# Inverting the delta-rule matrices: 32x32 diagonal blocks by substitution on VectorE in place of five of seven doubling levels

**Profiler page.** One profiled execution on the slowest core, in us unless ns is written; L12 is line 12 of the kernel. 1 busy time (PEld: TensorE's weight loads), 2 busy tenths in 40 slices (PEclk: granted clock), 3 DMA queues, 4 the chain that ended last, 5 costly groups with the idle time before them and its releaser, 6 DMA issues. The chain is left out here.

```text
span 725.7 us, 7998 instructions; the slowest of 8 cores (721.3 to 725.7 us)
## 1 busy us (share of the span) xinstructions
PE 622.3 (86%) x3240; PEld 434.2 (60%) x3240; DVE 378.3 (52%) x602; ACT 184.6 (25%) x325; POOL 191.9 (26%) x156
## 2 busy tenths in 40 slices
PE   0698999999999996979995849999299989988886
PEld 0523655555565544535553839999199956856772
DVE  0812001311121557257555688989968865567761
ACT  3623104000120244533324720003000023413420
POOL 0000010230000013033300356672678583212200
PEclk9998999999999999899998869999679999999999
DMA  8999310011272111100000000000000002253000
GB/s 254 343 330 305 97 59 29 29 59 58 88 211 90 47 30 58 41 18 29 2 0 0 16 1 1 1 1 1 1 1 1 1 0 89 73 160 88 1 1 29
DMA packets 9732, 47.88 MB, mean 66 GB/s; under 512 B 1088, under 2 KB 1472, under 8 KB 8288
## 3 DMA queue, kind: packets, MB, share of 16 engines
q1 hardware_dynamic: 9696, 47.37, 20.8%
HBM read 44.22 MB, written 3.15 MB: 65 GB/s over the span
## 5 line engine op out<-in xcount | busy, mean ns | idle before, releaser
L646 PE MATMUL ps<-arena 128*128 128x512 f32 (+4 forms) x928 | 285.1, 465 | 4.1 <-DVE arena L1391 2.1
L646 PEld LDWEIGHTS ps<-arena 128*128 128x128 f32 x928 | 158.4, 193 | 122.4 <-issue 109.6
L1980 POOL TENSOR_TENSOR arena<-arena 128x512 f32<-128x512 f32 x42 | 57.0, 1370 | 35.2 <-DVE arena L1733 28.9
L1609 DVE SCALAR_TENSOR_TENSOR arena<-arena,cols 128x1312 f32<-128x1312 f32 (+1 forms) x48 | 61.9, 1290 | 1.7
L844 PE MATMUL ps<-arena 128*128 128x128 f32 x336 | 45.0, 294 | 1.8 <-POOL arena L1980 1.8
L844 PEld LDWEIGHTS ps<-arena 128*128 128x128 f32 x336 | 42.9, 208 | 3.3 <-POOL arena L1980 3.3
L861 PE MATMUL ps<-arena 128*128 128x128 f32 x336 | 44.2, 276 | 0.0
L854 PE MATMUL ps<-arena 128*128 128x128 f32 x312 | 42.9, 281 | 0.0
L861 PEld LDWEIGHTS ps<-arena 128*128 128x128 f32 x336 | 40.9, 193 | 0.2 <-DVE arena L1726 0.2
L1459 DVE TENSOR_TENSOR arena<-ps,arena 128x512 f32<-128x512 f32 (+1 forms) x6 | 3.3, 557 | 70.1 <-PE ps L722 70.0
L854 PEld LDWEIGHTS ps<-arena 128*128 128x128 f32 x312 | 38.8, 195 | 0.8 <-DVE arena L1726 0.7
(11 more groups left out here) (257 smaller groups left out, 883.0 us busy)
## 6 DMA issues: line engine op xcount, KB each, us to landing
arena<-in_w_in SPq DMA_DIRECT2D x30, 512.0 KB, 4.1
arena<-in_ada_w SPq DMA_DIRECT2D x6, 2048.0 KB, 23.8
arena<-in_x SPq DMA_DIRECT2D x9, 512.0 KB, 10.0
arena<-in_w_out SPq DMA_DIRECT2D x8, 512.0 KB, 6.9
dk_spill<-arena SPq DMA_DIRECT2D x1, 1280.0 KB, 10.2
dv_spill<-arena SPq DMA_DIRECT2D x1, 1280.0 KB, 12.8
arena<-dk_spill SPq DMA_DIRECT2D x1, 1280.0 KB, 6.8
arena<-dv_spill SPq DMA_DIRECT2D x1, 1280.0 KB, 7.2
```

What stands on the lines that cost most here:

```text
L646: last = nc.tensor.matmul(ps[:, 3 * parity + bank, at:at + w], w_ring[:, i % W_RING, k * P:(k + 1) * P], hT[:, k, s:s + w], start=(k == 0) ...
L1609: op = V.scalar_tensor_tensor(out=dst[:, 0:n], in0=src[:, j:j + n], scalar=wj, in1=dst[:, 0:n], op0=ALU.mult, op1=ALU.add)
L1980: G.tensor_tensor(b["M"], b["P"], mask, ALU.mult).then_inc(sm["m_done"], 1)
```

**Starting point.**

| | before |
|---|---|
| median of 3 runs | 744.95 us |
| lowest, highest run | 744.2, 797.69 us |
| profiled execution, span of its slowest core | 725.7 us |
| spans of the 8 cores in it | 721.3 to 725.7 us |
| PE busy, share of the span | 622.3 us, 86% |
| DVE busy | 378.3 us, 52% |
| ACT busy | 184.6 us, 25% |
| POOL busy | 191.9 us, 26% |

**Reference program.**

```python
gam = cumsum(g)                                   # log decay within the chunk
dec = where(i >= j, exp(gam_i - gam_j), 0)
a_mat = where(i > j, (beta * k) @ k.T * dec, 0)   # strictly lower
t_mat = triangular_solve(eye + a_mat, eye)        # its inverse
u, w = t_mat @ (v * beta), t_mat @ (k * beta * exp(gam))
v_new = u - w @ s                                 # then chunk by chunk, state s
o = q_dec @ s + (q @ k.T * dec) @ v_new
s = s * g_last + k_dec.T @ v_new
```

**Modification.** Levels 1 to 16 are dropped, and two remain (block sizes 32 and 64). All seven jobs' matrices are built first, in a pipeline with two sets of PSUM banks and buffers. After each, ScalarE copies the four 32x32 diagonal blocks of its four matrices into `blocks`; a 32x32 transposition on VectorE then puts one whole block on each partition (28 matrices x 4 blocks on 112 of 128 partitions). VectorE inverts the lower and the upper triangle of all of them in 31 steps of four instructions each, and two transpositions and four copies each on VectorE and ScalarE put the blocks into `Q_all` and `P_all`. Row values come from a transposition of a broadcast column on TensorE, without ScalarE's copy before it. Inverses and work buffers have new places. The core's own rows of `x` are loaded after the tenth update of the state, to another address. `matrix(q)` holds the former products of keys by weights.

```diff
-LEVELS = [1 << i for i in range(7)]
+BLK = 32
+LEVELS = [32, 64]
...
-        def inv_buf(b):
-            return {"gbc": view(b, 8, P), "M": view(b, H, P), "N": view(b + 2, H, P), "tmp": view(b, H, P),
-                    "At": view(b + 4, H, P), "E": view(b + 6, 8, P), "P": view(b + 6, H, P), "X": view(b + 8, H, P)}
-
-        iv = [[inv_buf(b) for b in (0, 10, 20, 30)], [inv_buf(b) for b in (0, 10, 41)]]
-
-        EARLY = [0, 1, 2]
+        At_all = view(0, NJ * H, P)
+        P_all = view(14, NJ * H, P)
+        Q_all = view(115, NJ * H, P)
+        E_ring = [view(28, 2 * H, P), view(32, 2 * H, P)]
+        tmp_ring = [view(36, H, P), view(38, H, P)]
+
...
+        SQ = BLK * BLK
+        blocks = view(40, BLK, BLK)
+        A_blk = view(44, BLK, BLK)
+        T_blk = view(48, BLK, BLK)
+        step_lo, step_up = view(52, 256), view(139, 256)
+        Q_blk = view(40, BLK, BLK)
+        P_blk = view(28, BLK, BLK)
+        N_BLK = 2 * 2 * (BLK - 1)
+
+        def slot_buf(m, n, x):
+            return {"M": view(m, H, P), "N": view(n, H, P), "X": view(x, H, P)}
+
+        slot = [slot_buf(b, b + 2, b + 4) for b in (28, 34, 40, 46)]
+        iv = [slot, [slot[0], slot[1], slot_buf(177, 179, 141)]]
+
+        EARLY = [0, 1]
+        N_LEV = len(LEVELS)
...
-        x_buf = view(131, D)
+        x_buf = view(83, D)
...
-            sp.dma_start(x_buf, xv[OWN]).then_inc(sm["x2_in"], 16)
...
+            sp.wait_ge(sm["ds_mm"], N_CTX + 6)
+            sp.dma_start(x_buf, xv[OWN]).then_inc(sm["x2_in"], 16)
...
+            def row_values(q):
+                pe.wait_ge(sm["gt_d"], GT_ALL)
+                if q < 2:
                     pe.wait_ge(sm["evac_done"], NG - 1)
                     pe.wait_ge(sm["halo_done"], NG - 1)
+                else:
+                    pe.wait_ge(sm["ex_done"], total(n_ex, q - 1))
+                for d, (c, g0) in enumerate(lanes_of(q)):
                     for h in range(H):
+                        last = tr(ps[:, 4 * (q % 2) + d, h * P:(h + 1) * P],
+                                  rowv[:, c, g0 + h:g0 + h + 1].broadcast_to([P, P]), ident)
+                last.then_inc(sm["gb_mm"], 1)
...
+            for q in range(NJ):
+                if q not in EARLY:
+                    row_values(q)
+                key_products(q)
...
-                for lev in range(6):
+                for lev in range(N_LEV):
...
+            def take_blocks(q):
+                act.wait_ge(sm["at_done"], total(n_at, q + 1))
+                if q == 0:
+                    act.wait_ge(sm["cleared"], 1)
+                for d in range(P // BLK):
+                    rows = slice(d * BLK, (d + 1) * BLK)
+                    op = A(blocks[rows, :, H * q:H * q + H].rearrange("p i h -> p h i"),
+                           At_of(q)[rows, :, d * BLK:(d + 1) * BLK], ACT.Copy)
+                op.then_inc(sm["blk_in"], 1)
+
+            for q in range(NJ):
+                act.wait_ge(sm["ex_done"], total(n_ex, q + 1))
+                E = E_of(q)[:, 0:n_ex(q), :]
+                A(E, E, ACT.Exp).then_inc(sm["e_done"], 1)
+                if weighed_by_act(q):
+                    act.wait_ge(sm["e_done"], q + 1)
+                    if q >= 2:
+                        act.wait_ge(sm["at_done"], total(n_at, q - 1))
+                    for d, to, (c, g0) in weighed(q):
+                        for h in range(H):
+                            op = A(to[:, h, :], E_of(q)[:, 4 * d + h, :], ACT.Copy,
+                                   scale=colb[:, c, g0 + h:g0 + h + 1])
+                    op.then_inc(sm["act_w"], 1)
+                if q > 0:
+                    take_blocks(q - 1)
+            take_blocks(NJ - 1)
+            act.wait_ge(sm["q_blk_done"], 1)
+            act.wait_ge(sm["cleared"], 3)
+            for d in range(P // BLK):
+                rows = slice(d * BLK, (d + 1) * BLK)
+                A(Q_all[rows, :, d * BLK:(d + 1) * BLK],
+                  Q_blk[rows, :, 0:NJ * H].rearrange("p i m -> p m i"), ACT.Copy).then_inc(sm["q_placed"], 1)
...
+            def invert_blocks():
+                dve.wait_ge(sm["blk_in"], NJ)
+                V.transpose(A_blk, blocks).then_inc(sm["blk_step"], 1)
+                dve.wait_ge(sm["cleared"], 3)
+                for j in range(BLK - 1):
+                    lo, up = slice(j + 1, BLK), slice(0, BLK - 1 - j)
+                    to_j, from_j = slice(0, j + 1), slice(BLK - 1 - j, BLK)
+                    n, w = BLK - 1 - j, j + 1
+                    f_lo = step_lo[:, 0:n * w].rearrange("p (a b) -> p a b", b=w)
+                    f_up = step_up[:, 0:n * w].rearrange("p (a b) -> p a b", b=w)
+                    done = 1 + 4 * j
+                    dve.wait_ge(sm["blk_step"], max(done - 1, 1))
+                    V.tensor_tensor(f_lo, A_blk[:, lo, j:j + 1].broadcast_to([P, n, w]),
+                                    T_blk[:, j:j + 1, to_j].broadcast_to([P, n, w]), ALU.mult
+                                    ).then_inc(sm["blk_step"], 1)
+                    dve.wait_ge(sm["blk_step"], done)
+                    V.tensor_tensor(f_up, A_blk[:, up, BLK - 1 - j:BLK - j].broadcast_to([P, n, w]),
+                                    T_blk[:, BLK - 1 - j:BLK - j, from_j].broadcast_to([P, n, w]), ALU.mult
+                                    ).then_inc(sm["blk_step"], 1)
+                    dve.wait_ge(sm["blk_step"], done + 1)
+                    V.tensor_tensor(T_blk[:, lo, to_j], T_blk[:, lo, to_j], f_lo, ALU.subtract
+                                    ).then_inc(sm["blk_step"], 1)
+                    dve.wait_ge(sm["blk_step"], done + 2)
+                    V.tensor_tensor(T_blk[:, up, from_j], T_blk[:, up, from_j], f_up, ALU.subtract
+                                    ).then_inc(sm["blk_step"], 1)
+                dve.wait_ge(sm["blk_step"], 1 + N_BLK)
+                V.transpose(Q_blk, T_blk).then_inc(sm["q_blk_done"], 1)
+                V.transpose(P_blk, T_blk.rearrange("p i j -> p j i")).then_inc(sm["p_blk_done"], 1)
+                dve.wait_ge(sm["p_blk_done"], 1)
+                for d in range(P // BLK):
+                    rows = slice(d * BLK, (d + 1) * BLK)
+                    V.tensor_copy(P_all[rows, :, d * BLK:(d + 1) * BLK],
+                                  P_blk[rows, :, 0:NJ * H].rearrange("p j m -> p m j")).then_inc(sm["p_placed"], 1)
+            for q in range(1, NJ):
+                exponents(q)
+                matrix(q - 1)
+            matrix(NJ - 1)
+            invert_blocks()
...
-                    Qc = h3(q_of(q))
...
-                    V.tensor_tensor(Qc, b["At"], heads(cst("sib1")), ALU.mult).then_inc(sm["q_step"], 1)
-                    dve.wait_ge(sm["q_step"], 2 * q + 1)
-                    V.tensor_tensor(Qc, heads(ident), Qc, ALU.subtract).then_inc(sm["q_step"], 1)
...
+            def clear(what):
+                if what == 0:
+                    pool.wait_ge(sm["in_mm"], NG - 1)
+                    G.memset(blocks[:, :, NJ * H:BLK], 0.0).then_inc(sm["cleared"], 1)
+                if what == 2:
+                    G.memset(P_all, 0.0)
+                    G.memset(T_blk, 0.0).then_inc(sm["cleared"], 1)
+                    pool.wait_ge(sm["cleared"], 2)
+                    G.memset(T_blk.rearrange("p a b -> p (a b)")[:, 0:SQ:BLK + 1], 1.0)
+                if what == 4:
+                    pool.wait_ge(sm["aux_read"], len(AUX))
+                    G.memset(Q_all, 0.0).then_inc(sm["cleared"], 1)
```

More of the change, by code:

```diff
@@ L77 @@
 CONSTS = ["ident", "triu", "tril", "ones", "swap"]
-MASKS = ["neg_f", "neg_b"] + [f"sib{b}" for b in LEVELS] + [f"alt{b}" for b in LEVELS[1:]]
+MASKS = ["neg_f", "neg_b"] + [f"{kind}{b}" for kind in ("sib", "alt") for b in LEVELS]
 def segments(n):
@@ L221, in hybrid_block, with U_of @@
         QKo = view(135, 2, H * P)
+        U_PLACE = [job[-1] for job in JOBS] + [job[1] for job in JOBS if len(job) == 3]
+        def U_of(c):
+            return U_all[:, U_PLACE.index(c), :]
         def lanes_of(q):
@@ L241, in weighed_by_act @@
         def weighed_by_act(q):
-            return any(q in group[1::2] for group in INVERSES)
+            return q % 2 == 1
         def n_w(q):
@@ L264, in n_ua, with At_of, P_of, E_of @@
             return n_um(q) // 2
-        def inv_buf(b):
-            return {"gbc": view(b, 8, P), "M": view(b, H, P), "N": view(b + 2, H, P), "tmp": view(b, H, P),
-                    "At": view(b + 4, H, P), "E": view(b + 6, 8, P), "P": view(b + 6, H, P), "X": view(b + 8, H, P)}
-        iv = [[inv_buf(b) for b in (0, 10, 20, 30)], [inv_buf(b) for b in (0, 10, 41)]]
-        EARLY = [0, 1, 2]
+        At_all = view(0, NJ * H, P)
[3 more added lines that the diff above has]
+        tmp_ring = [view(36, H, P), view(38, H, P)]
+        def At_of(q):
+            return At_all[:, H * q:H * q + H, :]
+        def P_of(q):
+            return P_all[:, H * q:H * q + H, :]
+        def E_of(q):
+            return E_ring[q % 2]
+        def tmp_of(q):
```

(113 more changed lines are left out.)

110 lines of the change are left out of this document (20 added, 90 removed).

**Outcome.** New time over old: 0.9409, so faster.

| | before | after |
|---|---|---|
| median | 744.58 us | 700.63 us |
| lowest, highest run | 744.16, 797.69 us | 698.53, 700.91 us |
| ratio, 95% interval | | 0.9409, 0.9391 to 0.9427 |
| span, slowest core | 725.7 us | 699.1 us |
| PE, DVE, ACT, POOL busy | 622.3, 378.3, 184.6, 191.9 us | 554.9, 329.8, 192.0, 138.6 us |

The kernel is 44 us faster.

A forecast was written before the change was run, and what follows sets the result against it. The prediction held 172 us of building and inverting to lie on the path, with TensorE full in the levels. Its terms, 81 + 3 - 45, gave 39 us, less 5 us for waits: 711 us, range 699 to 728 us.

The forecast's parts named there:

- 28 pieces go, 2.9 us each, 81 us: In the doubling levels, where TensorE is full: 28 of 42 pieces (a job and level) go, 81 us less.
- The substitution stands alone and takes 31 us: Block inversion on VectorE, TensorE idle: 124 instructions of 0.25 us each add 31 us, waits for results covered by overlap.
- Building in one pipeline changes nothing, the first exponents come 3 us earlier: Building: seven jobs take 42 us, a 10 us gap stays, no change; without ScalarE's copies exponents start 3 us earlier.
- Gathering, transposing and placing take 10 us: Around the substitution: three transpositions add 4 us, gathering the last blocks 2 us, placing the inverses 4 us.
- TensorE's start at half clock costs 4 us: At the start of the levels after the substitution: TensorE begins at half clock, adding 4 us.
- 5 us more are lost to waits on GpSimd's clears: In the building pipeline: waits on GpSimd's clears take 5 us off the gain.
- Behind the inverses nothing changes: After the last update of the inverses: the prediction had no term for a change in time there.
- The late load of x hides: Load of the own rows of x, moved later: the last chunk and the projection hide it, no time added.
- The way to a slower kernel, 0.65 us per substitution instruction: In the substitution: narrow rows, broadcasts and semaphores make it 80 us, the whole 760 us; chance of slower 0.03.

**Why the prediction was right, and which of its terms were off.**

The main cause of the measured gain is that the doubling of the inverses is cut from six levels to two. Of 42 pieces (one job of four matrices, one level) 28 go, and nothing could run beside them since every later step waits for the last inverse. With the two levels alone, and the four small ones left out, the kernel before took 645.2 and 646.8 us where it had taken 728.3 us at the same clock: 79.3 us less inside the stretch of the inverses, 2.8 us a piece, and 3 us less behind it.

In runs at full clock the account is, step by step: kernel before 728.3 us; with two levels only, about 646 us (minus 82); all seven jobs built in one pipeline, 643.2 us (minus 3); blocks gathered, transposed and placed, 652.9 us (plus 9.7); 31 substitution steps, 684.4 us (plus 31.5). That is 43.9 us less, and the compared medians, with some or all cores at the lower grant of the clock, differ by the same: 744.58 to 700.63 us. By place in the traces at full clock, the 44 us are 2.7 us up to the first exponents, 38.3 us from there to the last update of the inverses, and 2.9 us behind it. The last of these is the clock's: cores whose grant fell in a pause behind the inverses took 146.9 us to the end, the others 144.0 us, in one and the same kernel. The two small steps of the account, 3 and 9.7 us, are therefore known to some 3 us only.

- **28 pieces go, 2.9 us each, 81 us.** Right: 79.3 us in the stretch itself. The price was the time of the levels divided by their 42 pieces, and it held because the levels ran at an even pace: TensorE was busy 95 to 100% of them at full clock. VectorE was busy 75 to 100%, and no run tells which of the two set the pace.
- **The substitution stands alone and takes 31 us.** Right: 31.5 us, in the trace (457.07 to 488.53 us) and by leaving the steps out (684.4 to 652.9 us). The figure came from how far apart small VectorE instructions start, not from how long each is listed: 256 elements last 0.42 us but start 0.33 us apart. That waiting for the result two instructions back would be covered held at 256 elements. At 31 elements the instructions started 0.12 us apart, where 0.09 us would follow from the forecast; over all steps the difference is about 1 us.
- **Building in one pipeline changes nothing, the first exponents come 3 us earlier.** Near. The first exponents came 2.7 us earlier (medians of the cores at full clock, 403.7 and 401.0 us). The pipeline needs 37 us where 42 us were expected. But the kernel before also spent more on building than the 51 us that were read: 29.4 + 27.4 = 56.8 us to the two groups' first masked products (VectorE's first instruction on a product of the levels), for 37.1 + 4.0 + 13.6 = 54.7 us after, 2 us less. The gap between the groups, put at 10 us, took 13.6 us: the late inverses are masked on VectorE and added on GpSimd, and only then come the second group's masks.
- **Gathering, transposing and placing take 10 us.** Right: 9.7 us by leaving them out, 10.2 us in the trace. Three transpositions took 4.4 us for 4. The last gathering took 1.7 us for 2, but VectorE waited only 0.57 us for it, and the copies into place, put at 4 us, ended 7 us after they began, with a transposition beside their first 2 us.
- **TensorE's start at half clock costs 4 us.** Too much: the kernel before pays for such starts too, in both of its groups, and the two levels left take 23.6 + 17.1 us in the changed kernel for 20.3 + 17.9 us in the kernel before with two levels. Only the 2.5 us between them are added.
- **5 us more are lost to waits on GpSimd's clears.** This is the term that was mis-sized most: it was nothing. In the profile of the kernel after, GpSimd was done with its two long clears 2.67 and 2.26 us before ScalarE had the next job ready for it, and VectorE's first step had no wait ahead of it.
- **Behind the inverses nothing changes.** The prediction had no term there, and 2.9 us came, by the clock as said above. That part of the gain is luck; what decides whether the grant falls in that pause, no run shows.
- **The late load of x hides.** Right: the kernel before with this part alone took 728.23 us at full clock against 728.0 to 728.8 us.
- **The way to a slower kernel, 0.65 us per substitution instruction.** It did not come: narrow rows and broadcasts had hardly a price, the longest instruction started 0.34 us after the one ahead.

So the predicted 711 us lay 10 us above the measured 700.6 us: 5 us for clears that cost nothing, 3 us behind the inverses for which there was no term, and 1.5 to 2 us each for the start at half clock and for building, less some 2 us by which the pieces gave less and the steps took more. The mechanism and the two large terms stood.

**What to carry to other kernels.**

Before work moves from TensorE to VectorE, price both by what their queues start per microsecond in the trace: 28 pieces at 2.8 us for 124 small instructions at 0.25 us is a gain even with TensorE idle throughout, because the doubling spent full 128x128 products on blocks of 2 to 16 (the profile lists them as 128x128 in every level). Charge the new stage only what it pays beyond the old one (of TensorE's start at half clock that was 2.5 us of the 4 us charged), and look for the glue: here a third as much as the steps themselves went into gathering, transposing and placing. When two profiles differ ahead of the changed code, run the old kernel again first.

**What the runs showed of the hardware that was not expected.**

- TensorE's granted clock was 0.81 in the stretch from 320 to 400 us in some executions and 1.00 in others of the same kernel, with TensorE busy all the time in both. It came to single pairs of cores: in one execution of the kernel before cores 2 and 3 spanned 740.5 and 740.1 us at 0.926 and 0.923 mean, cores 0 and 1 of the same die 723.6 and 724.6 us at 0.955. It costs 16 us of 728. In the first four executions of the kernel after all eight cores had it (mean clock 0.888 to 0.900), in two later ones none (0.918 to 0.929). The Trainium skill, "TensorE: Matmul & The Clock Gate", section "Seeing it yourself", tells of a peak-current limit of 13/16 that takes a whole die once three of its cores run dense matmuls, and holds while they do. The value agrees with 0.81; that it takes the whole die, or comes whenever its cores are busy, does not: the eight cores ran the same stretch at 1.00 when the kernel took 728 us, and half a die had it at 745 us. Here the measurement decides.
- ScalarE's copies of 32x896 elements into place, read with a stride, took 6.97 us for four, 1.74 us each; VectorE's four of the same size took 3.77 us. From "ScalarE: Activation LUTs" of the Trainium skill, section "What ACT_TABLE_LOAD costs", 0.93 us each would follow, as an estimate; the trace does not agree, with nearly twice that. They end last (497 us in the profile of the kernel after, VectorE's at 495.4 us), and the first mask waits 1.42 us for them.
- A 32x32 block transposition of 128x1024 elements took 1.25 us, and 1.88 us when its input was read column by column.
- A short fall of the clock is worth as much as a small step of the change: from the last update to the end cores took 144.0 or 146.8 us, in one kernel and the same execution, by whether the grant fell in a pause of TensorE in the attention. In the profile of the kernel after, TensorE was busy 3.71 and 2.86 us of the 5 us windows from 610 and 615 us on core 0 and on core 3 alike; core 0 was at 1.00 from 620 to 625 us, core 3 at 0.76.
